# Dilated attention, eight cores: the queries of the second and third pattern read in place at strides

## The diff under test

Blocks of dilation 4 and 16 take their queries from `qT` itself, every 16th element of the row (32 bytes apart). For dilation 4 the four runs `j` are 4 elements apart. The tile `q16`, the copy, its semaphore and the waits on it are gone. The columns of the scores, the masks and all that follows are the same.

```diff
-def queries(q, q16, p):
+def queries(q, p):
     q0, ncol = p["q0"], p["ncol"]
     if p["d"] == 1:
         return q[:, q0:q0 + ncol]
     if p["d"] == 16:
-        return q16[:, q0:q0 + ncol]
+        r, m0 = q0 // 128, q0 % 128
+        return q[:].rearrange("p (m r) -> p r m", r=16)[:, r, m0:m0 + ncol]
     r, m0 = q0 // 512, q0 % 512 // 4
-    return q16[:].rearrange("p (j r m) -> p r j m", j=4, r=4)[:, r, :, m0:m0 + ncol // 4]
+    return q[:].rearrange("p (m j r) -> p r j m", j=4, r=4)[:, r, :, m0:m0 + ncol // 4]
...
-                q16 = SB(s2, "q16", [128, NT], BF16)
...
             if hd >= 2:
                 h.wait_ge(s_sc, N_BLOCKS * (hd - 1))
-                h.wait_ge(s_q16, hd - 1)
...
-                if hd < 8:
-                    h.wait_ge(d_hq[hd % 2], 16 * (hd // 2 + 1))
-                    if hd == 0:
-                        h.wait_ge(s_rot, N_QK)
-                    if hd >= 1:
-                        h.wait_ge(s_sc, N_BLOCKS * hd)
-                    h.tensor_copy(out=q16[:].rearrange("p (r m) -> p r m", r=16),
-                                  in_=qT[hd % 2][:].rearrange("p (m r) -> p r m", r=16)).then_inc(s_q16, 1)
...
-            if b == 8:
-                h.wait_ge(s_q16, hd + 1)
...
                 m = h.matmul(columns(psc[n % NPS], p), lhsT=kT[sl][:, k0:k0 + 127 * d + 1:d],
-                             rhs=queries(qT[sl], q16, p), start=False, stop=last)
+                             rhs=queries(qT[sl], p), start=False, stop=last)
```

More of the change, by code:

```diff
@@ L491, in build @@
         s_rot = sem("s_rot")
-        s_q16 = sem("s_q16")
         s_sc = sem("s_sc")
@@ L700, in sp_program @@
                     h.wait_ge(s_sc, 7 * N_BLOCKS)
-                    h.wait_ge(s_q16, 7)
                     h.dma_start(out=mixF[:], in_=GFS.rearrange("c p k -> p c k")).then_inc(d_mf, 16)
```

## What the kernel has to compute

```python
DILATED_PATTERNS = ((128, 1), (512, 4), (2048, 16))      # (window, dilation)

def _dilated_window_branch(q, k, v, window, dilation):
    # query at p attends to p + dilation*j, |j| <= window/(2*dilation)
    to_sub = lambda t: t.reshape(B, L, dilation, H, Dh).transpose(0, 2, 1, 3, 4)
    qs, ks, vs = to_sub(q), to_sub(k), to_sub(v)
    ...
    scores = jnp.einsum('brnqhd,brnkhd->brnhqk', qblk, kb) * scale
    scores = jnp.where(valid, scores, -jnp.inf)
    p = jnp.exp(scores - m); s = jnp.sum(p, axis=-1)
    o = jnp.einsum('brnhqk,brnkhd->brnqhd', p / s, vb)
    ...
# the three outputs: weights = softmax over the patterns of m + log(s)
```

## Where the time went without the edit

| | |
|---|---|
| median of 3 runs | 1359.52 us |
| profiled execution, its own time | 1356.03 us |
| its span, slowest core | 1354.5 us (cores 1344.1 to 1354.5) |
| TensorE busy | 1283.0 us, 95% of the span |
| VectorE / ScalarE / GpSimd busy | 798.1 / 552.5 / 299.6 us |
| granted TensorE clock, cores | 0.990 to 0.994 |
| scores in the trace, core 0 | 870.9 to 1051.8 us |
| copies to `q16` between 891.4 and 1029.2 us, core 0 | 7, of 3.97 us each (median) |

### Its profile

The page is one execution under the profiler, slowest core; times in us unless marked ns, Lnnn a source line. Parts: engine busy times, 40 slices in busy tenths (PEclk is TensorE's granted clock), DMA queues, the critical chain, the costliest instruction groups (busy, mean ns, idle before and its releaser), DMA issues.

```text
span 1354.5 us, 22421 instructions; the slowest of 8 cores (1344.1 to 1354.5 us)
## 1 busy us (share of the span) xinstructions
PE 1283.0 (95%) x6838; PEld 626.5 (46%) x6838; DVE 798.1 (59%) x1144; ACT 552.5 (41%) x971; POOL 299.6 (22%) x220
## 2 busy tenths in 40 slices
PE   0799997999999999999999999999999988999998
PEld 0344443444444444444444444476666543444443
DVE  5747779979897336888801788267666343122221
ACT  3344534455444434444413444477777541000000
POOL 0100000000000006777711677323333300000000
PEclk9899998999999999999999999999999999999999
DMA  9996394424253981533263361278657899444454
GB/s 212 235 259 220 104 293 117 156 68 162 60 172 82 229 176 51 117 83 75 61 146 91 110 161 39 91 212 244 176 170 256 199 182 156 154 151 151 151 155 140
DMA packets 129973, 205.44 MB, mean 152 GB/s; under 512 B 9538, under 2 KB 99396, under 8 KB 119108
## 3 DMA queue, kind: packets, MB, share of 16 engines
q1 hardware_dynamic: 108708, 169.92, 39.9%
q0 software_dynamic: 21152, 34.10, 16.9%
HBM read 187.74 MB, written 50.33 MB: 176 GB/s over the span
## 4 chain that ended last, share of the span: by engine, by line
PE 83%; DMA 8%; DVE 4%; issue 3%; ACT 2%; SPq 0%; DVEq 0%; ACTq 0%; POOLq 0%
PE ps_pacc L871 33%; PE ps_py L1131 16%; PE ps_pacc L867 10%; PE ps_pacc L896 9%; PE ps_pnum L1018 3%; PE ps_pden L1020 2%; PE ps_psc L983 2%; PE ps_pt L1051 2%; PE ps_psc L979 2%; DMA sb_wbf<-w_in 2%; DMA sb_TB<-dft 2%; DMA sb_xq_t<-x_t 1%; DMA VR<-sb_ot 1%; PE ps_pss L962 1%; DMA sb_xq<-w_u 1%
## 5 line engine op out<-in xcount | busy, mean ns | idle before, releaser
L871 PE MATMUL ps_pacc<-sb_hTa,sb_wbf 128*128 128x512 bf16 x2048 | 453.6, 379 | 0.0
L871 PEld LDWEIGHTS ps_pacc<-sb_hTa,sb_wbf 128*128 128x128 bf16 x2048 | 200.2, 98 | 242.1 <-issue 1.1
L1492 DVE TENSOR_TENSOR sb_yo<-ps_py,sb_xr 128x512 f32<-128x512 f32 x64 | 44.3, 692 | 180.0 <-PE ps_py L1131 180.0
L1250 ACT ACTIVATE sb_PT<-ps_psc 128x512 bf16<-128x512 f32 x192 | 110.7, 595 | 37.3 <-PE ps_psc L983 37.1
L1131 PE MATMUL ps_py<-sb_wo,sb_mixA 128*128 128x512 bf16 x512 | 122.2, 382 | 2.9 <-DVE sb_mixF L1485 2.9
L743 POOL DMA_DIRECT2D sb_wbf<-w_in x24 | 13.3, 556 | 497.0 <-PE ps_pacc L871 353.7
L766 POOL TENSOR_TENSOR sb_ot<-sb_t 64x512 bf16<-64x512 f32 x80 | 101.9, 1273 | 90.0 <-DVE sb_t L1437 89.6
L1131 PE MATMUL ps_py<-sb_wo,sb_mixF 128*128 128x512 bf16 x512 | 121.5, 380 | 0.0
L1285 DVE TENSOR_TENSOR sb_xacc<-sb_xacc,sb_sqb 128x512 f32<-128x512 f32 x140 | 96.9, 692 | 40.3 <-ACT sb_sqb L1145 27.3
L763 POOL TENSOR_TENSOR sb_t<-sb_ot,sb_cosT 64x512 f32<-64x512 bf16 x80 | 107.4, 1343 | 46.4 <-DVE sb_ot L1425 46.2
L1182 ACT ACTIVATE sb_sq<-ps_pacc 128x512 bf16<-128x512 f32 x80 | 47.8, 597 | 151.6 <-PE ps_pacc L871 151.6
(11 more groups left out here) (131 smaller groups left out, 1758.2 us busy)
## 6 DMA issues: line engine op xcount, KB each, us to landing
sb_xq<-x_t SPq DMA_DIRECT2D x36, 1024.0 KB, 12.5
sb_wbf<-w_in POOLq DMA_DIRECT2D x24, 1024.0 KB, 11.6
sb_xr<-x_own SPq DMA_DIRECT2D x64, 256.0 KB, 3.2
y<-sb_yo SPq DMA_DIRECT2D x64, 256.0 KB, 2.5
VR<-sb_ot SPq DMA_DIRECT2D x64, 128.0 KB, 3.1
sb_xq<-w_u SPq DMA_DIRECT2D x8, 1024.0 KB, 10.1
KS<-sb_ot SPq DMA_DIRECT2D x64, 128.0 KB, 2.0
sb_kT<-KS SPq DMA_DIRECT2D x8, 1024.0 KB, 7.3
```

The source lines that it names most:

```text
L871: m = h.matmul(pacc[a][:], lhsT=wbf[:, sl, c, 128 * it.sub:128 * it.sub + 128], rhs=src[:, c, :], start=c == 0, stop=c == 15)
L1250: h.activation(out=PT[n % NP][:], in_=psc[n % NPS][:], func=AF.Exp, scale=ATT_SCALE).then_inc(s_pt, 1)
```

## On the chip

The kernel now needs 6.0% more time.

| | before | after |
|---|---|---|
| median | 1358.12 us (4 runs) | 1443.62 us (4 runs) |
| ratio after to before | | 1.0603, 95% interval 1.0559 to 1.0648 |
| profiled execution, its own time | 1356.03 us | 1449.58 us |
| spans of the cores | 1344.1 to 1354.5 us | 1425.4 to 1448.0 us |
| span of core 0 | 1354.5 us | 1434.2 us |

The kernel is 6% slower.

The account below looks back on a forecast made before the run. The prediction took TensorE to bound the attention: 23 us for strided moving reads, less 3 us for hidden weight-load lag and shorter waits, nothing for the copy, about 20 us on 1359.5, so 1379 us, range 1360 to 1392.

Parts of the forecast that it names:

- TensorE sets the pace in the attention, so longer score matmuls move the end: Attention: TensorE busy 37.35 of 40 us, ScalarE 32.14, so what makes a score matmul longer moves the end.
- The removed copy was off the path and worth nothing: GpSimd's query copy in the attention: no TensorE wait for it shows, so nothing was counted for removing it.
- A moving column at 32 bytes loses what a weight column loses, 45 ns for 128: Score matmuls of dilation 4 and 16: 128 moving columns take about 99 ns instead of 54.
- The term of 23 us: Score matmuls: 0.18 us lost per block of 512 columns, over 128 blocks in 8 heads, 23 us.
- The strongest way to the other side: Score matmuls: moving read buffered ahead, full rate at 32 bytes; 1359 us, or 1357; chance of the same 0.17.
- Hidden lag of weight loads and shrinking waits give 3 us back: Attention: longer streams hide part of weight-load lag, TensorE's 7.8 us of waits for ScalarE shrink; 3 us back.
- The range of 1360 to 1392 us: Whole kernel: the range given around the predicted 1379 us, with a chance of 0.81 for slower.

## Afterwards

### Why the prediction was wrong in size and right in kind

The main cause, shown by the runs: the moving operand of 128 blocks of score matmuls was read at 32 bytes between elements, and such a read takes 0.92 us for 512 columns where a contiguous one takes 0.22 to 0.25. That is 86.7 us of TensorE time in the stage that TensorE bounds; about 8 us of its waits for ScalarE went, and the kernel got 79.7 us slower on an undisturbed core (5.9% of its span), 6.0% in the measured ratio (interval 5.6% to 6.5%).

- **TensorE sets the pace in the attention, so longer score matmuls move the end: right.** It was busy 37.35 of 40 us there before and is busy 39.54 of 40 after, at clock 1.00. The stretch of the scores grew by 78.9 us on core 0 and the span by 79.7.
- **The removed copy was off the path and worth nothing: right.** With the copy and its waits removed and the queries read at unit stride, the kernel took 1357.42 us against 1358.81, ratio 0.9982 (0.9964 to 1.0000). GpSimd's 31.5 us less busy time bought about 0.2%, and by the interval 0.4% at most.
- **A moving column at 32 bytes loses what a weight column loses, 45 ns for 128: this step failed.** The forecast took the stride's price from the keys, loaded in 143 ns instead of 98, and put the moving read at 99 ns instead of 54 for 128 columns. Measured, 512 columns went from 0.24 to 0.93 us, so 128 cost about 230 ns: the surcharge is 170 ns and not 45. The term of 23 us measured 86.7 us, 3.8 times as much. The two operands don't have one price for a stride. The 143 ns was also a median over loads at 8 and at 32 bytes; those at 32 bytes alone took 148 ns in the median, which would have made the surcharge 50 ns, still far too small.
- **The strongest way to the other side, moving reads at full rate at 32 bytes: didn't occur** at any measured distance above 4 bytes. A read at 4 bytes cost at most 0.02 us more for 512 columns, one at 8 bytes cost double.
- **Hidden lag of weight loads and shrinking waits give 3 us back: right in direction, too small.** TensorE waited 15 times for ScalarE's exponentials before (8.7 us) and once after (0.9 us), so the waits gave 7.8 us back. The weight loads had little to give: before, four loads at 32 bytes lengthened a block by at most 0.03 us (0.25 instead of 0.22), and with the keys also at unit stride the changed kernel took 1434.9 us, against 1436.5 to 1449.6, and the scores of a block of dilation 16 0.91 us instead of 0.92.
- **The range of 1360 to 1392 us** had no room for this: its lower end stood for a moving read at almost no surcharge, and its upper end lay 32.5 us above the kernel before, 1.4 times the term taken from the weight loads. No row of the kernel before showed a strided moving operand, and one number for the other operand isn't a bound for this one.

With only the blocks of dilation 16 reading in place, the loss on core 0 was 35.2 us of the 79.7, so each pattern pays by itself, and the two about equally (42.9 and 43.8 us of matmul time).

### What to carry to other kernels

Keep the moving operand of a bf16 matmul at most 4 bytes from element to element where TensorE sets the pace; a sorting copy on an engine with time to spare is cheap against it (here 4 us of GpSimd for each head, off the path, against 10 us of TensorE). Strides belong on the weights if on either operand: the keys at 32 bytes cost at most 0.03 us a block. When a change brings an access pattern that no row of the trace shows on that operand, don't price it from another operand; give the range room for several times that number, or measure one matmul of it first.

### What the runs showed of the hardware

The price of a strided moving read in bf16 rises in proportion from 4 bytes (0.23 to 0.25 us for 512 columns) over 8 (0.45) and 12 (0.66) to 16 bytes (0.89 to 0.91) and stays there at 24, 30 and 32 (0.90 to 0.92). The Trainium skill, page "Advanced Engine Details and Errata", section "SBUF Cachelines", tells of lines of 16 bytes in SBUF (the memory that holds the operands), and says that at least two hits on a line are needed to absorb the latency of an access. The line of 16 bytes agrees with the flat end of these prices. Two hits weren't enough for the moving operand: at 8 bytes, with two elements in a line, 512 columns took 0.45 us, and only with four in a line (4 bytes) did they come within 0.02 us of the contiguous read.

Strided weight loads don't slow a strided moving read: with the weights at 8 bytes (dilation 4) and 32 bytes (dilation 16) the scores of a block took 0.905 and 0.92 us, with the weights at unit stride 0.90 and 0.91. The Trainium skill, page "TensorE: Matmul & The Clock Gate", section "Step-by-step: what each phase is for", says that weights and moving operand come through two independent read ports, and that loading weights takes nothing from the running matmul; the trace agrees to within 0.01 us.

The same stride has a different price on the two operands. On weights, 32 bytes lengthened a load from 98 to 148 ns in the median, most of it hidden (0.24 to 0.25 us for four matmuls of 128 columns instead of 0.22); on the moving operand it multiplied the time by about four. No run had both operands of these blocks at unit stride, so the 0.03 us is an upper bound for the strided weights.
